# Merging three gated branches on VectorE and moving half of a weight split to GpSimd, in a decoder step on eight cores

## The chip, the cores and the metric

The kernel runs as one program on the 8 cores of a Trainium2 chip. The metric is the device time in microseconds of the slowest core. Each core has its own TensorE (matrix products), VectorE, ScalarE and GpSimd (elementwise work) and SyncE (which issues most of the transfers), with an on-chip memory (SBUF) and an accumulator memory (PSUM).

## What is computed

One layer of a hybrid decoder. A normalised input goes through one projection that feeds three branches (latent attention, a gated linear recurrence, cross-attention to memory tokens) and their gates. The part that the change touches is the end:

```python
o = jnp.stack([o_a * silu(z_a), o_b * silu(z_b), o_c * silu(z_c)], axis=2)
proj = jnp.einsum('btne,ned->btnd', o, w_branch)                  # three projections, 512 -> 1024
gate = sigmoid(g_raw).reshape(b, t, N_BRANCH, D_MODEL)
y = jnp.einsum('btd,de->bte', jnp.sum(gate * proj, axis=2), w_out)  # sum over the 3 branches, 1024 -> 1024
return x + y, ...
```

A final RMS norm follows. There are 1024 prompt tokens and 8 requests with 8 new tokens each; everything is in 32-bit floats.

## The kernel before

**Tiling.** Each core holds 136 tokens of its own (`OWN`: 128 of the prompt and 8 new ones). Features lie on the 128 partitions, tokens on the free axis; the 1024 model features are 8 blocks (`DC`). In the last stage `d` counts blocks of the merged vector, which is the input of the output projection, and `e` blocks of its result.

**Products in parts.** To keep the accuracy of 32-bit floats the kernel writes a factor as a rounded high part (type fp32r) and what is left, the low part. The output projection adds three products: high weights by the high and the low part of the merged vector, in one product of 2 x 136 columns (L2021), and low weights (bf16) by the merged vector in bf16, 136 columns (L2024).

**The last stage, engine by engine.** Every engine has an instruction queue of its own in program order; semaphores tie the queues together.

- SyncE loads the remaining blocks of the output weights `wo` (L1929) and the core's own tokens, and at the end stores the result in three pieces.
- TensorE projects the branches (`project_branch`, L1430), three per block d, eight blocks; from block 4 on it waits until the gating of block d - 4 has emptied the bank. It then forms the output products. For the `LEADING` 3 output blocks it takes d = 0 to 6 first and d = 7 afterwards; each product waits for the split of its d (`s_yl`), and each output block for the split of its weights (`s_wol`). The remaining five output blocks follow, with the sums of squares of the final norm in between (L2015).
- VectorE multiplies, for each d, the three projections (in PSUM) with their gates, 3 x 136 elements, into one of two buffers `term` (L1987), and then computes the low part of weight block d (L1989). It may refill a buffer when the merge two blocks back is done. Afterwards it adds the residual to the output blocks (L1993, L1995) and does most of the final norm.
- GpSimd takes the three gated terms and makes their sum in two additions (L1969, L1971), waits for ScalarE's rounding, and subtracts it: the split (L1973).
- ScalarE rounds the merged block to fp32r (L1950), copies it to bf16 (L1951) and then rounds weight block d + 2 (L1945); blocks 0 and 1 are rounded ahead of the loop. From weight block 4 on, the rounding waits until the split of block e - 4 has freed the place.

The loops over d on GpSimd and VectorE are, in short:

```python
# GpSimd
nc.gpsimd.tensor_tensor(yT[:, d, :], term[d % 2][:, 0, :], term[d % 2][:, 1, :], ALU.add)
nc.gpsimd.tensor_tensor(yT[:, d, :], yT[:, d, :], term[d % 2][:, 2, :], ALU.add)
nc.gpsimd.tensor_tensor(yParts[:, d, OWN:2 * OWN], yT[:, d, :], yParts[:, d, 0:OWN], ALU.subtract)
# VectorE
nc.vector.tensor_tensor(term[d % 2], branch_view(d), mergeGate[:, d], ALU.mult)
nc.vector.tensor_tensor(woLow[d], wo[d], woHigh[d], ALU.subtract)
```

Earlier stages have operations that the prediction reads for comparison: GpSimd's and VectorE's splits of other weights (L489, L236), VectorE's sum of two halves of a product bank (L930) and its products of one size after another (L1012).

Of the kernel before, what the change touches and what calls it, by code (L numbers as in the profile page):

```python
# [20 lines left out]
F32 = mybir.dt.float32  # L21
# [3 lines left out]
ALU = mybir.AluOpType  # L25
ACT = mybir.ActivationFunctionType
AX = mybir.AxisListType

CORES = 8
D, DC = 1024, 8  # L30
# [4 lines left out]
OWN = NEW + BLK  # L35
# [45 lines left out]
def build(nc, x_t, mem_t, x_own, w_all, w_own, w_mem, w_uq, w_uk, w_ukt, w_uv, w_branch, w_out, vectors,  # L81
# [3 lines left out]
    with ctx:  # L85
# [7 lines left out]
        def sem(name):  # L93
            sems.append(nc.alloc_semaphore(name))
            return sems[-1]
# [1322 lines left out]
        wo = [place.take(DC, 128) for _ in range(WO_EARLY)]  # L1418
# [455 lines left out]
        term = [work.take(BRANCHES, OWN) for _ in range(2)]  # L1874
        yT = work.take(DC, OWN)
# [6 lines left out]
        RAW_FREE = 4  # L1882
# [4 lines left out]
        woHigh = [rounded(f"output_weights_high{e}", high_places[e], DC, 128) for e in range(DC)]  # L1887
        woLow = [rounded(f"output_weights_low{e}", after_keep + DC * 64 * e, DC, 128, BF16) for e in range(DC)]
        assert DC * DC * 64 <= 8 * 512
        yParts = rounded("merged_parts", work.at, DC, 2 * OWN)  # L1890
# [8 lines left out]
        LEADING = 3  # L1899
        s_woh = sem("output_weights_rounded")  # L1900
        s_wol = sem("output_weights_split")
        s_yh = sem("merged_rounded")
        s_yl = sem("merged_split")
        s_yb = sem("merged_in_bf16")
# [1 line left out]
        s_xo = sem("own_tokens_loaded")  # L1906
        s_bp6 = sem("branch_projected")
        s_tm = sem("branches_gated")
        s_ya = sem("two_branches_added")
        s_y = sem("merged")  # L1910
        s_op = sem("output_projected")
        s_res = sem("residual_added")
# [4 lines left out]
        s_inv6 = sem("final_inverse")  # L1917
        s_fin = sem("final_ready")
        s_finp = sem("final_ready_by_pool")

        def last_norm(engine, e0, e1):
            scale = rstdR.unsqueeze(1).to_broadcast([128, e1 - e0, OWN])
# [2 lines left out]
        with nc.Block() as block:  # L1925
            @block.sync
            def _(sp):
                for e in range(WO_EARLY, DC):
                    sp.dma_start(wo[e], w_out[e]).then_inc(s_wo[e], 16)  # L1929
                sp.dma_start(xOwn, x_own).then_inc(s_xo, 16)  # L1930
                for n, (e0, e1, by_vector) in enumerate(LAST_STEPS):
                    if by_vector:
                        sp.wait_ge(s_fin, n + 1)
                    else:
                        sp.wait_ge(s_finp, 1)
                    sp.dma_start(y_out[:, e0:e1, :], yOut[:, e0:e1, :]).then_inc(s_yst, 16)
                sp.wait_ge(s_yst, 16 * len(LAST_STEPS))

            @block.scalar
            def _(act):  # L1940
                def weights_high(e):
                    act.wait_ge(s_wo[e], 16)
                    if e >= RAW_FREE:
                        act.wait_ge(s_wol, e - RAW_FREE + 1)
                    nc.scalar.copy(woHigh[e], wo[e]).then_inc(s_woh, 1)  # L1945
                weights_high(0)
                weights_high(1)
                for d in range(DC):
                    act.wait_ge(s_y, d + 1)
                    nc.scalar.copy(yParts[:, d, 0:OWN], yT[:, d, :]).then_inc(s_yh, 1)  # L1950
                    nc.scalar.copy(yBf[:, d, :], yT[:, d, :]).then_inc(s_yb, 1)  # L1951
                    if d + 2 < DC:
                        weights_high(d + 2)

                nc.scalar.activation(rstdR[:, 0:1], epsilon, ACT.Sqrt).then_inc(s_warm, 1)
                for e in range(DC):
                    act.wait_ge(s_res, e + 1)
                    nc.scalar.activation(squareR[:, e, :], res[:, e, :], ACT.Square).then_inc(s_sq6, 1)  # L1958
                    nc.scalar.activation(resG[:, e, :], res[:, e, :], ACT.Copy, scale=vec[:, V_FIN + e:V_FIN + e + 1])\
                        .then_inc(s_gain6, 1)  # L1960
                act.wait_ge(s_sum6, 1)
                act.wait_ge(s_warm, 1)
                nc.scalar.activation(rstdR, bank(6, n=OWN), ACT.Sqrt, scale=1.0 / D, bias=epsilon).then_inc(s_root6, 1)  # L1963

            @block.gpsimd
            def _(pool):
                for d in range(DC):
                    pool.wait_ge(s_tm, d + 1)
                    nc.gpsimd.tensor_tensor(yT[:, d, :], term[d % 2][:, 0, :], term[d % 2][:, 1, :], ALU.add).then_inc(s_ya, 1)  # L1969
                    pool.wait_ge(s_ya, d + 1)  # L1970
                    nc.gpsimd.tensor_tensor(yT[:, d, :], yT[:, d, :], term[d % 2][:, 2, :], ALU.add).then_inc(s_y, 1)  # L1971
                    pool.wait_ge(s_yh, d + 1)
                    nc.gpsimd.tensor_tensor(yParts[:, d, OWN:2 * OWN], yT[:, d, :], yParts[:, d, 0:OWN].bitcast(F32), ALU.subtract)\  # L1973
                        .then_inc(s_yl, 1)
                pool.wait_ge(s_inv6, 1)
                pool.wait_ge(s_gain6, DC)
                for e0, e1, by_vector in LAST_STEPS:
                    if not by_vector:
                        last_norm(nc.gpsimd, e0, e1).then_inc(s_finp, 1)

            @block.vector
            def _(dve):
                for d in range(DC):
                    dve.wait_ge(s_bp6, d + 1)
                    if d >= 2:
                        dve.wait_ge(s_y, d - 1)
                    nc.vector.tensor_tensor(term[d % 2], branch_view(d), mergeGate[:, d], ALU.mult).then_inc(s_tm, 1)  # L1987
                    dve.wait_ge(s_woh, d + 1)
                    nc.vector.tensor_tensor(woLow[d], wo[d], woHigh[d].bitcast(F32), ALU.subtract).then_inc(s_wol, 1)  # L1989
                dve.wait_ge(s_xo, 16)  # L1990
                for e in range(DC):
                    dve.wait_ge(s_op, e + 1)
                    nc.vector.tensor_tensor(res[:, e, :], bank(OUT_BANK[e % OUT_BANKS], n=OWN), xOwn[:, e, :], ALU.add).then_inc(s_half, 1)  # L1993
                    dve.wait_ge(s_half, e + 1)
                    nc.vector.tensor_tensor(res[:, e, :], bank(OUT_BANK[e % OUT_BANKS], at=OWN, n=OWN), res[:, e, :], ALU.add).then_inc(s_res, 1)  # L1995
                dve.wait_ge(s_root6, 1)
                nc.vector.reciprocal(rstdR, rstdR).then_inc(s_inv6, 1)  # L1997
                dve.wait_ge(s_inv6, 1)
                dve.wait_ge(s_gain6, DC)
                for e0, e1, by_vector in LAST_STEPS:  # L2000
                    if by_vector:
                        last_norm(nc.vector, e0, e1).then_inc(s_fin, 1)

            @block.tensor
            def _(pe):
                for d in range(DC):
                    pe.wait_ge(s_wb[d], 16 * BRANCHES)
                    if d >= 4:
                        pe.wait_ge(s_tm, d - 3)
                    for n in range(BRANCHES if d >= FILLED else 1):  # L2010
                        mm = project_branch(d, n)
                    mm.then_inc(s_bp6, 1)
                def final_sum(e):
                    pe.wait_ge(s_sq6, e + 1)
                    return nc.tensor.matmul(bank(6, n=OWN), ones, squareR[:, e, :], start=e == 0, stop=e == DC - 1)  # L2015
                def output_product(e, d0, d1):

                    out = bank(OUT_BANK[e % OUT_BANKS], n=2 * OWN)
                    for d in range(d0, d1):
                        pe.wait_ge(s_yl, d + 1)  # L2020
                        nc.tensor.matmul(out, woHigh[e][:, d, :], yParts[:, d, :], start=d == 0, stop=False, skip_group_check=True)  # L2021
                    for d in range(d0, d1):
                        pe.wait_ge(s_yb, d + 1)
                        mm = nc.tensor.matmul(out[:, 0:OWN], woLow[e][:, d, :], yBf[:, d, :], start=False, stop=d == DC - 1,  # L2024
                                              skip_group_check=True)
                    return mm

                for e in range(LEADING):
                    pe.wait_ge(s_wol, e + 1)
                    output_product(e, 0, DC - 1)  # L2030
                for e in range(LEADING):
                    output_product(e, DC - 1, DC).then_inc(s_op, 1)
                for e in range(LEADING, DC):
                    pe.wait_ge(s_wol, e + 1)
                    if e >= OUT_BANKS:
                        pe.wait_ge(s_res, e - OUT_BANKS + 1)
                    output_product(e, 0, DC).then_inc(s_op, 1)
                    final_sum(e - LEADING)
                final_sum(DC - 3)
                final_sum(DC - 2)  # L2040
                final_sum(DC - 1).then_inc(s_sum6, 1)
# [103 lines left out]
```

## Time and profile before

| | |
|---|---|
| median of 3 runs | 542.04 us (541.89 to 543.91) |
| the profiled execution, its own time | 542.84 us |
| its span, slowest core (core 6) | 541.0 us |
| spans of the eight cores | 531.0 to 541.0 us |
| mean granted clock of TensorE | 0.965 to 0.970 |

The span runs from the first to the last instruction of a core; the execution's time holds 1.84 us more. The profile is that of core 6. In its lists of instructions, PE is TensorE's products and PEld its weight loads, DVE is VectorE, ACT ScalarE, POOL GpSimd and SP SyncE; an entry such as L1973 is a line of the kernel. In brackets stands how long the engine had been idle before, and what ended the idle time. The granted clock is a share of TensorE's full speed.

### The profile page before, as it was taken

The numbers are of one execution on the slowest core, as the hardware profiler recorded it, in microseconds if no ns is written. First come the engines' busy times: TensorE is split into PE (matmuls) and PEld (weight loads), VectorE is DVE, ScalarE is ACT, GpSimd is POOL, SyncE is SP. The second block draws the span as 40 slices with busy tenths as digits, with TensorE's granted clock in tenths as the row PEclk, the third lists the DMA queues.
The fourth block names the chain that finished last, engine by engine and source line by source line (L and its number), as shares of the span: only waits on it lengthen the run. The fifth ranks groups of instructions, "written<-read, shape, count | busy, mean of one in ns | idle before, by whom it ended". The sixth has DMA issues, their size and how long they took to land. (4 is left out here: it accounts for less than half of the span.)

```text
span 541.0 us, 8608 instructions; the slowest of 8 cores (531.0 to 541.0 us)
## 1 busy us (share of the span) xinstructions
PE 495.3 (92%) x3635; PEld 442.5 (82%) x3635; DVE 315.0 (58%) x401; ACT 209.1 (39%) x311; POOL 115.0 (21%) x79
## 2 busy tenths in 40 slices
PE   4999999999999998778987999998999798999975
PEld 2888899999999997767977998897976467668864
DVE  4892400365333336598999997398725663343733
ACT  5852320122111116376743455284425423221542
POOL 0660071133000002140044530002004430001830
PEclk9999999999999999897996999998999899999978
DMA  8840052113100000896464566376505753801601
GB/s 225 292 130 22 1 156 73 45 41 123 74 39 0 1 1 0 269 294 218 166 233 157 164 213 214 113 225 193 148 0 176 262 171 86 280 1 32 244 0 42
DMA packets 23768, 69.32 MB, mean 128 GB/s; under 512 B 3153, under 2 KB 5489, under 8 KB 23601
## 3 DMA queue, kind: packets, MB, share of 16 engines
q1 hardware_dynamic: 22034, 63.53, 36.5%
q0 software_dynamic: 1408, 4.72, 2.7%
q8 instruction: 29, 0.48, 0.4%
q10 hardware_dynamic: 288, 0.52, 0.3%
q14 instruction: 9, 0.07, 0.0%
HBM read 65.42 MB, written 2.29 MB: 125 GB/s over the span
## 5 line engine op out<-in xcount | busy, mean ns | idle before, releaser
L236 DVE TENSOR_TENSOR own_weights_low<-sb,own_weights_high 128x1024 bf16<-128x1024 f32 x56 | 71.8, 1321 | 10.8 <-ACT own_weights_high L232 5.5
L232 ACT CAST own_weights_high<-sb 128x1024 fp32r<-128x1024 f32 x56 | 57.4, 1045 | 47.0 <-PE ps L1069 35.2
L1062 PE MATMUL ps<-own_h_parts,own_weights_high 128*128 128x272 f32 x384 | 62.5, 306 | 5.0 <-ACT own_weights_high L232 2.9
L1062 PEld LDWEIGHTS ps<-own_h_parts,own_weights_high 128*128 128x128 f32 x384 | 52.9, 197 | 6.5 <-issue 4.7
L552 PE MATMUL ps<-h_high,weights_high 128*128 128x344 f32 x264 | 44.0, 322 | 0.6 <-DVE sb L462 0.6
L552 PE MATMUL ps<-h_low,weights_high 128*128 128x344 f32 x264 | 43.5, 320 | 0.0
L384 ACT ACTIVATE sb<-sb 128x1032 f32<-128x1032 f32 x8 | 8.5, 1067 | 88.4 <-DVE sb L462 88.4
L552 PEld LDWEIGHTS ps<-h_high,weights_high 128*128 128x128 f32 x264 | 41.7, 188 | 0.9 <-DVE sb L462 0.8
L552 PEld LDWEIGHTS ps<-h_low,weights_high 128*128 128x128 f32 x264 | 42.0, 188 | 0.0
L552 PE MATMUL ps<-h_high,weights_low 128*128 128x344 f32 x240 | 39.6, 320 | 0.0
L462 DVE TENSOR_TENSOR sb<-ps,sb 128x1032 f32<-128x1032 f32 x8 | 9.9, 1233 | 48.7 <-PE ps L552 48.7
L552 PEld LDWEIGHTS ps<-h_high,weights_low 128*128 128x128 f32 x240 | 38.2, 188 | 0.0
L489 POOL TENSOR_TENSOR weights_low<-raw_weights,weights_high 128x1024 fp32r<-128x1024 f32 x10 | 28.2, 2830 | 37.7 <-ACT weights_high L328 37.7
L1069 PE MATMUL ps<-sb,own_weights_low 128*128 128x136 bf16 x384 | 32.0, 228 | 0.1
L920 POOL TENSOR_TENSOR sb<-sb 128x272 f32<-128x272 f32 x10 | 22.0, 2196 | 43.4 <-ACT sb L829 43.4
L498 PE MATMUL ps<-weights_high,h_high 128*128 128x512 f32 x72 | 20.5, 422 | 7.0 <-ACT weights_high L341 7.0
L1069 PEld LDWEIGHTS ps<-sb,own_weights_low 128*128 128x128 bf16 x384 | 23.3, 100 | 4.0 <-DVE own_weights_low L236 0.7
L930 DVE TENSOR_REDUCE sb<-ps 128x272 f32<-128x544 f32 x23 | 16.4, 714 | 13.5 <-PE ps L1069 13.4
L1430 PE MATMUL ps<-sb 128*128 128x136 f32 x192 | 23.5, 282 | 0.3 <-PEq L1709 0.3
L1430 PEld LDWEIGHTS ps<-sb 128*128 128x128 f32 x192 | 22.6, 190 | 1.1 <-issue 1.0
L498 PEld LDWEIGHTS ps<-weights_high,h_high 128*128 128x128 f32 x72 | 14.0, 199 | 10.7 <-ACT weights_high L341 7.0
L328 ACT CAST weights_high<-raw_weights 128x1024 fp32r<-128x1024 f32 x13 | 13.4, 1042 | 24.1 <-PE ps L552 21.5
(319 smaller groups left out, 945.9 us busy)
## 6 DMA issues: line engine op xcount, KB each, us to landing
sb<-w_own SPq DMA_DIRECT2D x48, 512.0 KB, 4.7
raw_weights<-w_all SPq DMA_DIRECT2D x14, 512.0 KB, 3.8
sb<-w_branch SPq DMA_DIRECT2D x24, 256.0 KB, 6.4
sb<-w_mem SPq DMA_DIRECT2D x8, 512.0 KB, 8.4
sb<-w_out SPq DMA_DIRECT2D x8, 512.0 KB, 7.8
tokens<-x_t SPq DMA_DIRECT2D x7, 516.0 KB, 11.4
raw_weights<-w_own SPq DMA_DIRECT2D x3, 512.0 KB, 3.4
sb<-w_uq SPq DMA_DIRECT2D x3, 512.0 KB, 6.2
```

What stands on the lines that cost most here:

```text
L232: nc.scalar.copy(ownHigh[k % PARTS], ring[k % RING]).then_inc(s_ohi, 1)
L236: engine.tensor_tensor(ownLow[k % PARTS], ring[k % RING], ownHigh[k % PARTS].bitcast(F32), ALU.subtract)\
L328: nc.scalar.copy(wHigh[b % SPLIT], raw[b % RAW]).then_inc(s_bh, 1)
L462: nc.vector.tensor_tensor(spans_of(f), three(0 if h else 3), spans_of(rstd), ALU.mult).then_inc(s_be, 1)
L489: nc.gpsimd.tensor_tensor(wLow[b % SPLIT], raw[b % RAW], high, ALU.subtract).then_inc(s_bl, 1)
L498: return nc.tensor.matmul(bank(VALUE_BANK[i]), x[c][:, t0:t0 + 128], flat(w[:, 4 * c:4 * c + 4, :]), start=start, stop=stop)
L552: mm = nc.tensor.matmul(bank(first + s, n=SPAN), w[:, c, :], x[c][:, SPAN * s:SPAN * s + SPAN], start=part == 0 and c == 0, stop=part == l ...
L920: nc.gpsimd.tensor_tensor(group_out(g), group_out(g), sigmoids[SILU.index(g) % 2], ALU.mult).then_inc(s_gp, 1)
L930: nc.vector.tensor_reduce(group_out(g), group_parts(g), AX.X, ALU.add).then_inc(s_gs, 1)
L1062: nc.tensor.matmul(out, ownHigh[k % PARTS][:, c, :], hParts[:, c, :], start=c == 0, stop=False, skip_group_check=True)
L1069: mm = nc.tensor.matmul(out[:, 0:OWN], ownLow[k % PARTS][:, c, :], hBf[:, c, :], start=False, stop=c == DC - 1, skip_group_check=True)
L1430: mm = nc.tensor.matmul(branch_view(d)[:, n, :], wb[BRANCHES * d + n][:, k, :], oT[:, 4 * n + k, :], start=k == 0, stop=k == 3, skip_group ...
```

## The change

VectorE takes the merge whole: after the gating of block d it sums the three terms with one `tensor_reduce` over a view in which the branch is the innermost axis (three elements that lie 136 elements apart), and, when ScalarE has rounded the block, it does the split. The weight splits of the even blocks stay on VectorE, between its sum and its split; those of the odd blocks become GpSimd's only work in this loop. There are two semaphores for weight splits in place of one, and ScalarE and TensorE wait for the one that their block needs.

```diff
+        s_wop = sem("output_weights_split_by_pool")
-        s_ya = sem("two_branches_added")
+        def split_by_pool(e):
+            return e % 2 == 1
+
+        def wait_split(eng, e):
+            eng.wait_ge(s_wop if split_by_pool(e) else s_wol, e // 2 + 1)
...
@@ ScalarE
                     act.wait_ge(s_wo[e], 16)
                     if e >= RAW_FREE:
-                        act.wait_ge(s_wol, e - RAW_FREE + 1)
+                        wait_split(act, e - RAW_FREE)
                     nc.scalar.copy(woHigh[e], wo[e]).then_inc(s_woh, 1)
...
@@ GpSimd
-                for d in range(DC):
-                    pool.wait_ge(s_tm, d + 1)
-                    nc.gpsimd.tensor_tensor(yT[:, d, :], term[d % 2][:, 0, :], term[d % 2][:, 1, :], ALU.add).then_inc(s_ya, 1)
-                    pool.wait_ge(s_ya, d + 1)
-                    nc.gpsimd.tensor_tensor(yT[:, d, :], yT[:, d, :], term[d % 2][:, 2, :], ALU.add).then_inc(s_y, 1)
-                    pool.wait_ge(s_yh, d + 1)
-                    nc.gpsimd.tensor_tensor(yParts[:, d, OWN:2 * OWN], yT[:, d, :], yParts[:, d, 0:OWN].bitcast(F32), ALU.subtract)\
-                        .then_inc(s_yl, 1)
+                for e in range(1, DC, 2):
+                    pool.wait_ge(s_woh, e + 1)
+                    nc.gpsimd.tensor_tensor(woLow[e], wo[e], woHigh[e].bitcast(F32), ALU.subtract).then_inc(s_wop, 1)
...
@@ VectorE
                     nc.vector.tensor_tensor(term[d % 2], branch_view(d), mergeGate[:, d], ALU.mult).then_inc(s_tm, 1)
-                    dve.wait_ge(s_woh, d + 1)
-                    nc.vector.tensor_tensor(woLow[d], wo[d], woHigh[d].bitcast(F32), ALU.subtract).then_inc(s_wol, 1)
+                    dve.wait_ge(s_tm, d + 1)
+                    nc.vector.tensor_reduce(yT[:, d, :], term[d % 2].rearrange("p n t -> p t n"), AX.X, ALU.add).then_inc(s_y, 1)
+                    if not split_by_pool(d):
+                        dve.wait_ge(s_woh, d + 1)
+                        nc.vector.tensor_tensor(woLow[d], wo[d], woHigh[d].bitcast(F32), ALU.subtract).then_inc(s_wol, 1)
+                    dve.wait_ge(s_yh, d + 1)
+                    nc.vector.tensor_tensor(yParts[:, d, OWN:2 * OWN], yT[:, d, :], yParts[:, d, 0:OWN].bitcast(F32), ALU.subtract)\
+                        .then_inc(s_yl, 1)
...
@@ TensorE (both loops over output blocks)
-                    pe.wait_ge(s_wol, e + 1)
+                    wait_split(pe, e)
```

## Rows read from the trace of the kernel before

**Rows 1.** The page: the span, and each engine's busy us, share and instructions.

```profile
span 541.0 us, 8608 instructions; the slowest of 8 cores (531.0 to 541.0 us)
...
PE 495.3 (92%) x3635; PEld 442.5 (82%) x3635; DVE 315.0 (58%) x401; ACT 209.1 (39%) x311; POOL 115.0 (21%) x79
```

**Rows 2.** The chain that ended last: start us, us, what.

```profile
517.43 0.48 POOL merged_parts L1973
...
517.95 0.59 PE ps L2021
```

**Rows 3.** Core 6 by stretches: busy us of each engine, granted clock, DMA.

```profile
511.50:518.00 6.50, 1.64 (x10) 1.01 (x8) 3.90 (x5) 3.43 (x8) 5.09 (x9) 0.93 0.00 0
518.00:524.00 6.00, 6.00 (x37) 5.65 (x37) 0.00 (x0) 2.00 (x4) 1.27 (x3) 0.51 0.00 0
524.00:528.00 4.00, 4.00 (x43) 3.75 (x41) 2.21 (x8) 2.31 (x8) 0.00 (x0) 1.00 0.00 0
```

**Rows 4.** Timeline of the merge: start us, duration us, engine, line, what.

```profile
496.72 2.00 ACT L1945 CAST output_weights_high<-sb 128x1024 fp32r<-128x1024 f32 x2 [16.15 <-PEq L1709]
...
497.94 0.58 DVE L1987 TENSOR_TENSOR sb<-ps,sb 128x408 f32<-128x408 f32 x1 [2.39 <-PE ps L1430]
...
499.58 0.57 DVE L1987 TENSOR_TENSOR sb<-ps,sb 128x408 f32<-128x408 f32 x1
...
500.07 1.21 DVE L1989 TENSOR_TENSOR output_weights_low<-sb,output_weights_high 128x1024 bf16<-128x1024 f32 x1
...
503.01 0.48 POOL L1971 TENSOR_TENSOR sb<-sb 128x136 f32<-128x136 f32 x1
...
503.13 1.43 DVE L1989 TENSOR_TENSOR output_weights_low<-sb,output_weights_high 128x1024 bf16<-128x1024 f32 x1 [0.84 <-ACT output_weights_high L1945]
...
503.91 1.00 POOL L1973 TENSOR_TENSOR merged_parts<-sb,merged_parts 128x136 fp32r<-128x136 f32 x1 [0.42 <-ACT merged_parts L1950]
...
505.42 1.33 POOL L1971 TENSOR_TENSOR sb<-sb 128x136 f32<-128x136 f32 x1
...
506.79 0.30 ACT L1950 CAST merged_parts<-sb 128x136 fp32r<-128x136 f32 x1 [1.80 <-POOL sb L1971]
...
507.17 0.47 POOL L1973 TENSOR_TENSOR merged_parts<-sb,merged_parts 128x136 fp32r<-128x136 f32 x1 [0.41 <-ACT merged_parts L1950]
...
507.20 1.04 ACT L1945 CAST output_weights_high<-sb 128x1024 fp32r<-128x1024 f32 x1
...
512.31 0.47 POOL L1973 TENSOR_TENSOR merged_parts<-sb,merged_parts 128x136 fp32r<-128x136 f32 x1 [0.42 <-ACT merged_parts L1950]
```

**Rows 5.** Timeline of earlier stages: VectorE beside GpSimd's splits of 128x1024.

```profile
97.22 2.40 POOL L489 TENSOR_TENSOR weights_low<-raw_weights,weights_high 128x1024 fp32r<-128x1024 f32 x1 [5.19 <-ACT weights_high L328]
...
97.31 1.23 DVE L453 TENSOR_TENSOR sb<-ps,sb 64x1032 f32<-64x1032 f32 x1
...
98.57 2.13 DVE L455 TENSOR_TENSOR sb<-sb 64x1032 f32<-64x1032 f32 x1
...
122.15 4.09 POOL L489 TENSOR_TENSOR weights_low<-raw_weights,weights_high 128x1024 fp32r<-128x1024 f32 x1 [7.20 <-ACT weights_high L328]
...
124.08 2.25 DVE L467 COPY sb<-sb 128x136 f32<-128x136 f32 x1
```

**Rows 6.** Groups by shape (busy us, mean ns), and one GpSimd operation's timeline row.

```profile
L1012 DVE TENSOR_TENSOR sb<-sb 128x136 f32<-128x136 f32 x1 | 0.3, 283 | 0.0
...
L930 DVE TENSOR_REDUCE sb<-ps 128x272 f32<-128x544 f32 x23 | 16.4, 714 | 13.5 <-PE ps L1069 13.4
...
L489 POOL TENSOR_TENSOR weights_low<-raw_weights,weights_high 128x1024 fp32r<-128x1024 f32 x10 | 28.2, 2830 | 37.7 <-ACT weights_high L328 37.7
...
19.78 2.01 POOL L481 TENSOR_TENSOR sb<-sb 128x1032 f32<-128x1032 f32 x1 [1.18 <-ACT sb L336]
```

**Rows 7.** Core 0 by stretches, the columns as in the third group.

```profile
509.00:512.00 3.00, 3.00 (x16) 2.77 (x17) 0.00 (x0) 2.00 (x4) 1.29 (x3) 0.50 0.00 0
512.00:514.00 2.00, 2.00 (x23) 1.94 (x22) 0.00 (x0) 0.00 (x0) 0.00 (x0) 0.84 0.00 0
```

More of the change, by code:

```diff
@@ L2033, in _ @@
                 for e in range(LEADING, DC):
-                    pe.wait_ge(s_wol, e + 1)
+                    wait_split(pe, e)
                     if e >= OUT_BANKS:
```

## The prediction, made before the change was run

> **What bounds the kernel now.** The page comes first: over the span of 541.0 us TensorE is busy 92%, VectorE 58% and GpSimd 21%, averages that say nothing of one stage [rows 1]. All the edited lines lie in the last stage, so the chain that ended last is what to read. There each of eight blocks d passes VectorE's gating, two additions on GpSimd, ScalarE's rounding and GpSimd's split. The last split that TensorE waits for is that of d = 6, which ends at 517.91; TensorE starts again at 517.95 and then has no gap up to the final norm [rows 2]. Block 7 is split later, and is needed only after the products of the three leading output blocks, so it has slack. The end of the kernel therefore moves with one moment, "split 6", plus whatever the clock does afterwards.
>
> The table by stretches shows what that wait costs. From 511.5 to 518, behind the branch projections, TensorE is busy 1.64 of 6.5 us. From 518 to 524 its granted clock is 0.51 (the 1.2 GHz level), after that 1.00 [rows 3]. Work from 517.95 to about 524.2 thus runs at half speed, about 3.1 us more than at the full clock.
>
> What sets the pace of the merge: split 2 ends at 507.64 and split 4 at 512.78, so two blocks take 5.14 us [rows 4]. The critical chain holds GpSimd's operations, which are short when undisturbed (0.47 to 0.48 us) but 1.00 and 1.33 us where VectorE's weight split of 1.2 to 1.4 us lies over them [rows 4].
>
> **Who blocks whom.** This decides the case. GpSimd's split at 503.91 ends 0.35 us behind VectorE's weight split (504.56), that is, it ran only after it. The other way round, VectorE's weight split at 503.13 meets GpSimd's addition (503.01 to 503.49), takes 1.43 instead of 1.21 us and ends 1.07 us behind it [rows 4]. With longer operations the rule is plain: the GpSimd split of 128x1024 at 97.22 ends at 99.62; VectorE's operation at 98.57, both of whose inputs lie in SBUF, takes 2.13 us and ends 1.08 us behind that. A VectorE operation at 97.31 with one input in PSUM keeps its 1.23 us. And a VectorE copy of 136 elements at 124.08 waits out GpSimd's split (2.25 us) [rows 5]. So a GpSimd operation holds back VectorE's SBUF operations for its whole length, not for a share of it, and PSUM operations not at all.
>
> The Trainium skill (SBUF — State Buffer, section "SBUF: two separate sides") states it the same way: a shared port pair is an exclusive lock held for the whole instruction, taken by a GpSimd operation or by a VectorE operation with two SBUF inputs or in a two-port mode. By that rule, the trace agrees, and the change puts its two longest lock holders against each other.
>
> **The change, part by part.**
>
> *Removed from the chain:* per block GpSimd's two additions and its split, 8 x 3 operations. *Added to VectorE:* one sum over three terms of 128x136 (it reads 408 elements) and one split of 136 elements per block. *Moved:* weight splits 1, 3, 5, 7 go to GpSimd. No DMA moves, ScalarE's order stays, TensorE's order stays.
>
> *Durations.* Gating 0.58 us [rows 4]. The split of 136 elements: 0.28 us, from the VectorE operation of that size. The sum isn't in the trace with an SBUF input. From 0.283 us for 136 and 0.714 us for a sum that reads 544 elements comes 0.139 us plus 1.056 ns an element, so 0.57 us for 408 [rows 6]. Bounds: 0.36 us if it read two elements at a time, 0.71 us if it cost as much as the 544 one. I take 0.57, since the row is the same operation, also adding parts that lie apart. Weight split on VectorE 1.21 us, alone [rows 4]. GpSimd's weight split in bf16 isn't there either; the same subtraction into another type takes 2.40 us undisturbed [rows 5] and 2.83 on the mean of ten, waits included; another GpSimd operation of that size took 2.01 [rows 6]. I take 2.39, the median of the ten, and keep 2.01 and 2.83. ScalarE's rounding takes 0.30 us and began 0.04 us after the addition it waited for; with a hand-over on either side I take 0.35 [rows 4]. From a ready sum to the end of the next weight rounding on ScalarE: 506.75 to 508.24, 1.49 us [rows 4]. Operations of one engine with no wait between them start some 0.08 us before the previous one ends (gating at 499.58, the weight split at 500.07 [rows 4]); behind a wait on the engine's own result I take 0.03 us after it, an estimate from that hand-over.
>
> The Trainium skill (Vector Engine (DVE) Microarchitecture Reference, section 5.2) says that a stream stepping to a far address at every element costs about 1.7 ns instead of 1.05 on SBUF, which would make an estimated 0.85 us of the sum; no row here shows it, the reading from PSUM pays nothing. By it the shift worked out below would be 0.9 us larger (the three odd sums that lie open) and the time 546.2 us.
>
> *The walk.* Gating 0 starts at 497.94 [rows 4]; the sum of block 0 is ready at 497.94 + 0.58 + 0.03 + 0.57 = 499.12. Weight block 1 is rounded at 498.72, the end of the two roundings from 496.72 [rows 4], so GpSimd holds from 498.74 to 501.13. VectorE's weight split 0, ready at 499.04, ends 1.07 behind that, at 502.20; its small split at 502.40; gating 1 at 502.90; sum 1 at 503.50.
>
> Now a pair, counted from the sum of an odd block: small split from 0.35 to 0.63, gating of the even block to 1.13, its sum to 1.73. VectorE's weight split could start at 1.65, but ScalarE has rounded the next odd weight block at 1.49, so GpSimd starts at 1.50 and ends at 3.89. The VectorE weight split ends at 3.89 + 1.07 = 4.96, the small split at 5.16, the next gating at 5.66, the next sum at 6.26. If VectorE won this close race, GpSimd would follow at about 2.7 and hold to 5.1, and the small split would end at about 5.2: the same. Without any hold the pair takes 4.16, and the even block's small split ends at 3.06.
>
> So sum 3 is at 509.76, sum 5 at 516.02, and split 6 at 516.02 + 5.16 = 521.18, against 517.90: **3.3 us later**. Four holds cost 8.3 us; the shorter chain gives back 5.0. Each pair is 6.26 where it was 5.14.
>
> *Behind it.* Block 7 is split about 2 us after block 6 and TensorE needs it 6 us after; covered. ScalarE's later roundings wait for weight splits that are over (split 1 at 501.1, split 2 and 3 before 508.5), so nothing. GpSimd's last weight split ends near 519.9, and TensorE comes to block 7 more than 10 us later. TensorE's projection of block 7 waits for gating 3 near 509.2, where it now starts it: a few tenths, inside its idle time. The output products and the tail are unchanged. The clock: after split 6 the low level lasted 6.2 us on this core, but core 0 resumed at about 509 and had 0.50 up to 512 and 0.84 from 512 to 514, so its low level ended near 512.6, after 3.6 us [rows 7]. Such a spell costs half its length, so this can move the end by some 1.3 us; I add nothing.
>
> The profiled execution took 542.84 us, 1.84 more than its span; it becomes 546.1. It stands 0.8 above the median of the runs, 542.04, so the median becomes 542.04 + 3.3 = **545.3 us**.
>
> **Rivals.** A measurement of this kernel tells about 0.5% (2.7 us) from no change.
>
> *The port is no obstacle* (other side, 0.10): GpSimd's holds fall into gatings, sums and the wait for ScalarE, or do not hold VectorE. Then pairs take 4.16, split 6 ends at 499.12 + 2.43 + 2 x 4.16 + 3.06 = 512.9, 5.0 us sooner, TensorE hardly idles and the slow stretch (3.1) goes too: 534 to 537 us. It turns at holds of 1.25 us in place of 2.1. For it: gating in PSUM isn't held. Against: only 1.15 us of a block lie free of the port, and GpSimd is released just as VectorE's own weight split comes up.
>
> *The cost is smaller than a measurement shows* (0.32): GpSimd's split takes 2.01 (four times 0.38 less, so +1.8), or the clock's return gives back 1.3 us: 543.8 or 544.0, and 542.5 with both. For it: core 0's clock. Against: the operation of 2.01 is not the same one; the subtraction took 2.40.
>
> *The cost is larger, same side:* GpSimd at 2.83 gives four times 0.44 more, +5.1, 547.1; a sum at 0.71 adds 0.4, at 0.36 takes off 0.6; the clock may add 1.3.
>
> **Numbers.** The forecast's mechanism (VectorE and GpSimd take turns, split 6 later) has 0.90 altogether; 0.58 of it lies over 0.5%, 0.32 within. Its own range is 542.5 to 548.4 (547.1 and 1.3). The 8-in-10 range is 541.9 to 548.4: the 0.10 on the fast side is left out, and some 0.05 at the top; its low end lies 0.6 under that of the mechanism, what a faster sum would give. Faster 0.10, same 0.32, slower 0.58.
>
> **What would show it.** Right: GpSimd's four splits at 2.4 us, longer where VectorE came first; VectorE's even weight splits at 3 us instead of 1.2 to 1.4, the sum at 0.57; pairs of 6.3 us; split 6 over 23 us behind gating 0 (20.0 before), TensorE idle longer before it. Wrong: weight splits on VectorE still at 1.2 us, pairs near 4.2, or TensorE at the full clock throughout; then the port is not the cause. A sum that is itself held by GpSimd would show at over 2 us.

## The result and the profile after

The changed kernel is slower: 546.73 us in the median of 16 runs against 542.49 us for the kernel before, and by the ratio 1.0070 (95% interval 1.0054 to 1.0087), which is 3.8 us at 542.49. The forecast was 3.3 us (0.6%), slower, in the range 541.9 to 548.4. A few executions of the changed kernel were disturbed and don't count in the ratio.

The page of the changed kernel, now from core 5, whose span is the longest:

```profile
span 543.4 us, 8600 instructions; the slowest of 8 cores (535.9 to 543.4 us)
...
PE 492.8 (91%) x3635; PEld 439.8 (81%) x3635; DVE 323.4 (60%) x413; ACT 209.3 (39%) x311; POOL 108.0 (20%) x59
```

VectorE is busy 323.4 us where it was 315.0, GpSimd 108.0 where it was 115.0 [rows 1]. Neither difference tells anything of the end. The chain that ended last does (start us, us, what):

```profile
510.09 0.62 DVE sb L1990
510.71 0.41 DVE output_weights_low L1993
511.11 2.73 issue
513.84 0.29 DVE merged_parts L1995
...
520.19 0.30 DVE merged_parts L1995
...
520.53 0.59 PE ps L2028
```

Before, the last link ahead of the output products was GpSimd's small split [rows 2]. Now that is VectorE's (L1995, until 520.48), and ahead of it stand pieces called "issue" of 2.73 us and the like: time in which the chain waits for nothing that semaphores show. The timeline of core 5 says what that is (L1988 gating, L1990 the sum, L1993 VectorE's weight split, L1995 its small split, L1975 GpSimd's weight split):

```profile
496.77 0.58 DVE L1988 TENSOR_TENSOR sb<-ps,sb 128x408 f32<-128x408 f32 x1 [2.39 <-PE ps L1430]
497.38 0.62 DVE L1990 TENSOR_REDUCE sb<-sb 128x136 f32<-128x408 f32 x1
497.62 2.36 POOL L1975 TENSOR_TENSOR output_weights_low<-sb,output_weights_high 128x1024 bf16<-128x1024 f32 x1 [57.77 <-ACT output_weights_high L1951]
497.92 3.14 DVE L1993 TENSOR_TENSOR output_weights_low<-sb,output_weights_high 128x1024 bf16<-128x1024 f32 x1
...
504.15 1.22 DVE L1993 TENSOR_TENSOR output_weights_low<-sb,output_weights_high 128x1024 bf16<-128x1024 f32 x1
...
504.44 3.15 POOL L1975 TENSOR_TENSOR output_weights_low<-sb,output_weights_high 128x1024 bf16<-128x1024 f32 x1 [4.46 <-ACT output_weights_high L1951]
...
505.29 2.46 DVE L1995 TENSOR_TENSOR merged_parts<-sb,merged_parts 128x136 fp32r<-128x136 f32 x1
...
508.27 0.62 DVE L1990 TENSOR_REDUCE sb<-sb 128x136 f32<-128x408 f32 x1
...
510.09 0.62 DVE L1990 TENSOR_REDUCE sb<-sb 128x136 f32<-128x408 f32 x1
510.46 2.37 POOL L1975 TENSOR_TENSOR output_weights_low<-sb,output_weights_high 128x1024 bf16<-128x1024 f32 x1 [2.88 <-ACT output_weights_high L1951]
510.63 3.29 DVE L1993 TENSOR_TENSOR output_weights_low<-sb,output_weights_high 128x1024 bf16<-128x1024 f32 x1
...
513.84 0.29 DVE L1995 TENSOR_TENSOR merged_parts<-sb,merged_parts 128x136 fp32r<-128x136 f32 x1
...
514.65 0.62 DVE L1990 TENSOR_REDUCE sb<-sb 128x136 f32<-128x408 f32 x1
...
517.01 3.25 DVE L1993 TENSOR_TENSOR output_weights_low<-sb,output_weights_high 128x1024 bf16<-128x1024 f32 x1
...
520.19 0.29 DVE L1995 TENSOR_TENSOR merged_parts<-sb,merged_parts 128x136 fp32r<-128x136 f32 x1
...
520.53 0.59 PE L2028 MATMUL ps<-merged_parts,output_weights_high 128*128 128x272 f32 x1 [3.93 <-DVE merged_parts L1995]
```

From 510.46 GpSimd works for 2.37 us, to 512.83. VectorE's weight split comes 0.17 us later, is recorded with 3.29 us in place of 1.21 [rows 4] and ends at 513.92, 1.09 us behind GpSimd: it did its whole work after GpSimd's. In the pair ahead of it the order is the other one: the weights of block 2 had come late from memory, so ScalarE rounded block 3 late, VectorE won (504.15, 1.22 us), GpSimd followed (3.15 us), and then VectorE's small split paid (505.29, 2.46 us). The two orders cost nearly the same: this second one occurs on cores 1 and 5 only, where split 6 ends 23.7 us behind gating 0, against 23.6 on the other six. Sum 3 ends at 508.89 and sum 5 at 515.27: 6.38 us a pair where two blocks took 5.14 before [rows 4]. From gating 0 (496.77) to the end of split 6 (520.48) it is 23.7 us; it was 20.0 [rows 2, 4]. Before, it was 20.0 us on seven cores and 20.5 on one.

The stretches of core 5 after the projections, with busy us of PE, PEld, DVE, ACT and POOL, granted clock and DMA:

```profile
511.50:518.00 6.50, 1.39 (x6) 0.65 (x4) 6.06 (x8) 2.67 (x6) 2.49 (x2) 0.83 0.00 0
518.00:520.50 2.50, 0.00 (x0) 0.00 (x0) 2.50 (x3) 0.00 (x0) 1.19 (x1) 0.50 0.00 0
520.50:526.50 6.00, 5.97 (x37) 5.62 (x37) 1.39 (x3) 2.00 (x4) 0.00 (x0) 0.54 0.00 0
526.50:530.00 3.50, 3.50 (x34) 3.25 (x32) 2.21 (x8) 2.10 (x8) 0.00 (x0) 1.00 0.00 0
```

These answer to [rows 3]: TensorE is idle for longer before split 6 (it does nothing from 518 to 520.5) and after it works through its spell at 0.54 to 526.5, as long as the one before. From there on nothing differs: from TensorE's return to the end of its last product 17.0 us pass on this core, 17.2 on core 6 before. So the later split 6 reaches the end in full.

### The profile page after: what moved, and what is told of

It is laid out like the page before. It is cut to its first block and busy times, and to the rows that moved or that the text cites. A ratio compares the mean times of both kernels' runs of the same rounds, so it can differ in the third digit from the quotient of the medians.

```text
span 543.4 us, 8600 instructions; the slowest of 8 cores (535.9 to 543.4 us)
## 1 busy us (share of the span) xinstructions
PE 492.8 (91%) x3635; PEld 439.8 (81%) x3635; DVE 323.4 (60%) x413; ACT 209.3 (39%) x311; POOL 108.0 (20%) x59
## 5 line engine op out<-in xcount | busy, mean ns | idle before, releaser
L236 DVE TENSOR_TENSOR own_weights_low<-sb,own_weights_high 128x1024 bf16<-128x1024 f32 x56 | 70.7, 1300 | 10.7 <-PEq L290 5.3
L1062 PE MATMUL ps<-own_h_parts,own_weights_high 128*128 128x272 f32 x384 | 61.3, 303 | 6.0 <-ACT own_weights_high L232 2.8
L1062 PEld LDWEIGHTS ps<-own_h_parts,own_weights_high 128*128 128x128 f32 x384 | 51.8, 192 | 7.6 <-issue 4.6
L498 PE MATMUL ps<-weights_high,h_high 128*128 128x512 f32 x72 | 20.5, 422 | 7.7 <-ACT weights_high L341 7.7
L1430 PE MATMUL ps<-sb 128*128 128x136 f32 x192 | 23.8, 282 | 0.8 <-DVE sb L1988 0.5
L1430 PEld LDWEIGHTS ps<-sb 128*128 128x128 f32 x192 | 22.6, 190 | 1.8 <-issue 1.7
L1975 POOL TENSOR_TENSOR output_weights_low<-sb,output_weights_high 128x1024 bf16<-128x1024 f32 x4 | 10.2, 2555 | 69.1 <-ACT output_weights_high L1951 69.1
```

The source lines that it names most:

```text
L236: engine.tensor_tensor(ownLow[k % PARTS], ring[k % RING], ownHigh[k % PARTS].bitcast(F32), ALU.subtract)\
L498: return nc.tensor.matmul(bank(VALUE_BANK[i]), x[c][:, t0:t0 + 128], flat(w[:, 4 * c:4 * c + 4, :]), start=start, stop=stop)
L1062: nc.tensor.matmul(out, ownHigh[k % PARTS][:, c, :], hParts[:, c, :], start=c == 0, stop=False, skip_group_check=True)
L1430: mm = nc.tensor.matmul(branch_view(d)[:, n, :], wb[BRANCHES * d + n][:, k, :], oT[:, 4 * n + k, :], start=k == 0, stop=k == 3, skip_group ...
L1975: nc.gpsimd.tensor_tensor(woLow[e], wo[e], woHigh[e].bitcast(F32), ALU.subtract).then_inc(s_wop, 1)
```

## The experiments

All are compared with the kernel before on the same chip. Four of them (all weight splits on VectorE, the other phase, half a hold, weight splits deferred with the merge on VectorE) shared a chip on which that kernel took 547.23 us in the median; the other four shared one on which it took 542.54 us. So times are read as ratios, and places in the trace from gating 0.

**All weight splits on VectorE, none on GpSimd.** The merge stays on VectorE. Beside the line below, GpSimd's loop goes, and every wait for a weight split takes VectorE's semaphore.

```diff
         def split_by_pool(e):
-            return e % 2 == 1
+            return False
```

> The changed kernel, but VectorE does all eight weight splits and GpSimd none in this loop. Theory (VectorE and GpSimd take turns on SBUF): without GpSimd's holds each block takes 2.49 us on VectorE (gating 0.58, sum 0.62, weight split 1.21, small split 0.29, less overlaps), the weight splits stay at 1.21 us, and split 6 ends 6 x 2.49 + 2.57 = 17.5 us behind gating 0, against 20.0 in the kernel before and 23.7 in the changed one: some 2.5 us faster than before, about 540 us, a little more if the clock returns sooner. Rival (VectorE simply has too much work now, the holds are shade): four more weight splits on VectorE make the changed kernel worse, split 6 at 27 us or more, about 550 us.

Measured: ratio 0.9914 (0.9893 to 0.9935), 542.44 us. More work for VectorE, and the kernel is faster than both others. The timeline of its slowest core:

```profile
515.47 0.58 DVE L1985 TENSOR_TENSOR sb<-ps,sb 128x408 f32<-128x408 f32 x1
516.08 0.62 DVE L1987 TENSOR_REDUCE sb<-sb 128x136 f32<-128x408 f32 x1
516.62 1.21 DVE L1990 TENSOR_TENSOR output_weights_low<-sb,output_weights_high 128x1024 bf16<-128x1024 f32 x1
517.75 0.29 DVE L1992 TENSOR_TENSOR merged_parts<-sb,merged_parts 128x136 fp32r<-128x136 f32 x1
517.96 0.57 DVE L1985 TENSOR_TENSOR sb<-ps,sb 128x408 f32<-128x408 f32 x1
```

A block takes 2.49 us (515.47 to 517.96), the weight split 1.21, and split 6 ends 17.5 us behind gating 0 on that core (17.5 to 18.6 over all). VectorE's amount of work is not the cause. That the gain is 4.7 us and not 2.5 goes with TensorE's part: from its return to its last product 14.5 us pass on cores 3, 4 and 7 (7 is the slowest core), where the control below has 16.0 to 17.2. On these three cores the granted clock of this stretch was 1.00 from the start. The other five took 14.8 to 16.6 us. The expectation had "a little more" for the clock and no number.

**The same work, another phase.** One wait is added, so that GpSimd's hold starts behind the even block's split.

```diff
                 for e in range(1, DC, 2):
                     pool.wait_ge(s_woh, e + 1)
+                    pool.wait_ge(s_yl, e)
```

> The changed kernel with one wait more: GpSimd's weight split e begins only when the merge of block e - 1 is split. The work is the same on each engine, only its phase differs. Theory: the hold of 2.36 us then lies over the gating, the sum and the wait for ScalarE of the odd block, which do not need the port, and holds back only the small split, by 0.73 us in place of 2.1; a pair takes 5.0 us, split 6 ends 3 x 5.03 + 2.57 = 17.7 us behind gating 0, some 2.3 us faster than before, about 540 us. Rival (VectorE has too much work): nothing changes against the changed kernel, 546 us. Rival (sum of the engines' work on one port decides): VectorE's and GpSimd's SBUF operations are the same, so the pair stays at 6.3 us.

Measured: ratio 0.9924 (0.9905 to 0.9943), 543.70 us. In its trace:

```profile
509.44 1.22 DVE L1994 TENSOR_TENSOR output_weights_low<-sb,output_weights_high 128x1024 bf16<-128x1024 f32 x1
...
510.78 0.57 DVE L1989 TENSOR_TENSOR sb<-ps,sb 128x408 f32<-128x408 f32 x1
511.01 2.36 POOL L1976 TENSOR_TENSOR output_weights_low<-sb,output_weights_high 128x1024 bf16<-128x1024 f32 x1 [3.21 <-ACT output_weights_high L1951]
511.39 0.62 DVE L1991 TENSOR_REDUCE sb<-sb 128x136 f32<-128x408 f32 x1
...
512.38 1.15 DVE L1996 TENSOR_TENSOR merged_parts<-sb,merged_parts 128x136 fp32r<-128x136 f32 x1 [0.37 <-ACT merged_parts L1956]
...
513.46 0.57 DVE L1989 TENSOR_TENSOR sb<-ps,sb 128x408 f32<-128x408 f32 x1
...
514.59 1.22 DVE L1994 TENSOR_TENSOR output_weights_low<-sb,output_weights_high 128x1024 bf16<-128x1024 f32 x1
```

GpSimd holds from 511.01 to 513.37. Gating (from PSUM, 0.57) and the sum (0.62) run beside it undisturbed; the small split at 512.38 takes 1.15 us instead of 0.30 and is all that pays; the weight splits at 509.44 and 514.59 take 1.22. The pair is 5.15 us (509.44 to 514.59), where 5.0 was expected; split 6 ends 18.0 to 19.3 us behind gating 0, where 17.7 was. Not one operation was taken away. That the sum reads SBUF and isn't held shows that not every SBUF operation of VectorE waits.

**Half a hold.**

```diff
-                    nc.gpsimd.tensor_tensor(woLow[e], wo[e], woHigh[e].bitcast(F32), ALU.subtract).then_inc(s_wop, 1)
+                    nc.gpsimd.tensor_tensor(woLow[e][:, 0:4, :], wo[e][:, 0:4, :], woHigh[e][:, 0:4, :].bitcast(F32), ALU.subtract).then_inc(s_wop, 1)
...
-                        mm = nc.tensor.matmul(out[:, 0:OWN], woLow[e][:, d, :], yBf[:, d, :], start=False, stop=d == DC - 1,
+                        mm = nc.tensor.matmul(out[:, 0:OWN], woLow[e - 1 if e % 2 and d >= 4 else e][:, d, :], yBf[:, d, :], start=False, stop=d == DC - 1,
```

> The changed kernel with GpSimd's weight splits on half of the block (512 of 1024 elements); for the odd output blocks TensorE reads the other half of the low part from the even neighbour, so the odd output blocks lack half their own low part. Theory: each of four holds shrinks from 2.36 to about 1.27 us, split 6 ends 23.7 - 4 x 1.09 = 19.3 us behind gating 0, and the kernel is back at the time before (within 1 us): the break-even of the prediction at holds of 1.25 us. Rival (VectorE has too much work): no change, 546 us.

Measured: ratio 0.9991 (0.9972 to 1.0010), no difference from the kernel before. The two groups of weight splits (duration ns min/median/max):

```profile
L1975 POOL TENSOR_TENSOR output_weights_low<-sb,output_weights_high x4: 1264/1271/1278, 503.2 to 519.1; 128x512 bf16<-128x512 f32 x4
```

```profile
L1993 DVE TENSOR_TENSOR output_weights_low<-sb,output_weights_high x4: 2053/2184/2210, 503.5 to 519.3; 128x1024 bf16<-128x1024 f32 x4
```

GpSimd's take 1.27 us, and VectorE's 2.18: 1.27 less 0.3 on top of 1.21, still one after the other. Split 6 ends 19.0 to 19.6 us behind gating 0 on seven cores, 20.6 on one, against 20.0; on most cores that is 0.4 to 1.0 us sooner, too little for the times to show. The expectation took the prediction's break-even of 1.25 us for the length of GpSimd's operation. In the prediction it is what one hold costs the chain, beside 2.1 us for the whole hold (5.0 us shared by four). Against 15.5 us with next to no hold (the next run), four half holds cost 3.5 to 4.1 us, so one costs 0.9 to 1.0: a little under the break-even, and the times fit that without fixing where it lies.

**Next to no hold.** The same two lines with `[:, 0, 0:8]` in place of `[:, 0:4, :]` on GpSimd, and all low parts of the odd output blocks taken from the even neighbour. Like the run before it, this kernel leaves out part of the low products, so it is no candidate for use.

> The changed kernel with GpSimd's four weight splits cut to 8 elements (the odd output blocks take the low part of their even neighbour), so that its holds all but vanish while VectorE's work stays. Theory (turns on the port): pairs of 1.81 + 2.49 = 4.30 us, split 6 at 3 x 4.30 + 2.57 = 15.5 us behind gating 0, 8 us sooner than in the changed kernel and 4.5 sooner than before: 0.8 to 1.2% faster than before. Rival (VectorE's new sum and small split are the cost): split 6 stays at 23 us.

Measured: ratio 0.9904 (0.9879 to 0.9928), 537.29 us. Split 6 ends 15.5 us behind gating 0 on two cores and up to 17.2 on the others. What is late there is another thing, which the expectation had left out. On the slowest core:

```profile
502.02 1.05 ACT L1951 CAST output_weights_high<-sb 128x1024 fp32r<-128x1024 f32 x1 [2.44 <-DMA sb<-w_out]
502.98 0.30 ACT L1956 CAST merged_parts<-sb 128x136 fp32r<-128x136 f32 x1
...
503.31 0.30 DVE L1995 TENSOR_TENSOR merged_parts<-sb,merged_parts 128x136 fp32r<-128x136 f32 x1 [1.78 <-ACT merged_parts L1956]
```

ScalarE sat idle for 2.44 us until the weights of block 2 had arrived, and since the rounding of those weights stands ahead of the rounding of merged block 1 in its queue, block 1's small split waited 1.78 us for it.

**The second half of the change alone.** The kernel before, its merge on GpSimd, which also takes the odd weight splits.

```diff
                         .then_inc(s_yl, 1)
+                    if d % 2 == 0:
+                        pool.wait_ge(s_woh, d + 2)
+                        nc.gpsimd.tensor_tensor(woLow[d + 1], wo[d + 1], woHigh[d + 1].bitcast(F32), ALU.subtract).then_inc(s_wop, 1)
...
-                    dve.wait_ge(s_woh, d + 1)
-                    nc.vector.tensor_tensor(woLow[d], wo[d], woHigh[d].bitcast(F32), ALU.subtract).then_inc(s_wol, 1)
+                    if d % 2 == 0:
+                        dve.wait_ge(s_woh, d + 1)
+                        nc.vector.tensor_tensor(woLow[d], wo[d], woHigh[d].bitcast(F32), ALU.subtract).then_inc(s_wol, 1)
```

> The kernel before with the second half of the change alone: GpSimd keeps the merge and takes the odd weight splits too, each behind the merge of the even block. Theory: three GpSimd operations of a block take 1.9 us with the waits, twice that and 2.36 for the weight split is 6.2 us a pair, up to 7.4 where VectorE's even weight split lies over it, so split 6 ends 21 to 25 us behind gating 0 (20.0 before). Rival (relieving VectorE is what matters): below 20 us.

Measured, one profiled run: 545.79 us, split 6 at 24.6 us behind gating 0 on every core, at the upper end of what was expected. The kernel before took 541.15 to 543.62 us on this chip. So the move of weight splits to GpSimd loses by itself (by the trace of every core; the time is that of one run), and the move of the merge to VectorE gains by itself (the first experiment).

**The kernel before again, as a control.**

> The kernel before, unchanged, profiled on the chip of the runs beside it: a control for granted clocks. Expected by every theory: split 6 ends 20.0 us behind gating 0.

Measured: 542.00 us, split 6 at 20.0 to 20.6 us. The granted clocks of its slowest core, core 3:

```profile
500.00:512.50 12.50, 12.50 (x94) 12.50 (x93) 8.35 (x10) 7.22 (x15) 10.04 (x15) 0.83 0.68 246
517.20:520.00 2.80, 2.80 (x15) 2.65 (x15) 0.00 (x0) 1.83 (x4) 1.30 (x3) 0.50 0.00 0
520.00:524.00 4.00, 4.00 (x30) 3.66 (x28) 0.24 (x1) 0.16 (x1) 0.00 (x0) 0.62 0.00 0
524.00:528.00 4.00, 4.00 (x42) 3.88 (x42) 2.43 (x10) 2.31 (x8) 0.00 (x0) 1.00 0.00 0
```

**Weight splits deferred, the merge on VectorE.** The first three output blocks need weight splits 0, 1 and 2 only; the others can wait until the merge is over. `split_weights(e)` stands for the wait and the subtraction that the removed lines held; blocks 3 to 5 follow the merge, 6 and 7 the first two residuals.

```diff
-                    if not split_by_pool(d):
-                        dve.wait_ge(s_woh, d + 1)
-                        nc.vector.tensor_tensor(woLow[d], wo[d], woHigh[d].bitcast(F32), ALU.subtract).then_inc(s_wol, 1)
+                    if d < LEADING:
+                        split_weights(d)
...
+                for e in range(LEADING, 6):
+                    split_weights(e)
                 dve.wait_ge(s_xo, 16)
...
+                    if e < 2:
+                        split_weights(e + 6)
...
-                    if d + 2 < DC:
+                    if d + 2 < DC - 1:
                         weights_high(d + 2)
+                weights_high(DC - 1)
```

> VectorE does everything, but only weight splits 0, 1 and 2 stay in the merge loop, since the first three output blocks need no others; 3, 4, 5 follow behind block 7, 6 and 7 behind the first residuals; ScalarE's rounding of weight block 7 moves behind the loop. Theory: the blocks take 2.49 us three times and then 1.81 us, split 6 ends at 14.8 us behind gating 0, about when TensorE's projections end (13.7), so TensorE hardly idles and its clock need not fall: 5.2 us from the earlier split and up to 3.1 us from the clock, 534 to 537 us. Rival (the start of the output products is not what ends the kernel): under 2 us.

Measured: ratio 0.9902 (0.9881 to 0.9924), 541.51 us: 0.0098 x 547.23 = 5.4 us less than the kernel before. It beats both kernels, and its ratio is the lowest of the versions that compute everything, though its interval overlaps those of the other three. Split 6 ends 14.8 to 15.9 us behind gating 0. Its chain on the slowest core:

```profile
501.41 17.18 PE ps L1430 x128
518.59 0.97 PE ps L2032 x7
519.57 0.51 PE ps L2035 x7
```

and the stretches of that core, the columns as above:

```profile
505.00:518.00 13.00, 13.00 (x98) 13.00 (x96) 10.54 (x20) 7.78 (x16) 0.00 (x0) 0.83 0.84 262
518.00:524.00 6.00, 6.00 (x56) 5.69 (x55) 5.27 (x8) 3.06 (x6) 0.00 (x0) 0.86 0.00 0
```

TensorE goes from its projections (L1430) into the output products without a gap: nothing of the merge is on the chain of this core any more. The gain lies at the lower end of the expectation's 5.2 to 8.3 us. What holds it there is, by this trace, the clock. The expectation had the projections end 13.7 us behind gating 0; at 0.83 they end 16.0 us behind it on this core, and 14.9 to 16.0 over all. The 0.50 spell is gone, but the output products start at 0.86: from the first low product (L2035) to the end of the three leading blocks they take 4.26 us, where a core at the full clock in the first experiment took 3.91.

**The same deferral, the merge left on GpSimd.** The same edits on the kernel before; VectorE starts the deferred splits after the small split of block 6.

> The kernel before, merge still on GpSimd, with the weight splits 3 to 7 deferred behind the merge loop on VectorE (as in the kernel that deferred them with the merge on VectorE, which came out 1.0% faster than before). Theory: from block 3 on nobody contests the port, a block takes 0.48 + 0.48 + 0.30 + 0.47 us and the hand-overs, 1.9 us; split 6 ends 9.7 + 4 x 1.9 = 17.3 us behind gating 0, so 2.6 us sooner than before, about 0.5% faster. That would put half of the other kernel's gain on the deferral and half on the engine of the merge. Rival (the merge on VectorE is what gains): no change against before.

Measured: ratio 0.9923 (0.9892 to 0.9954), 537.59 us; split 6 at 16.3 to 16.5 us on all cores. The deferral alone brings most of the 1.0%, as the merge on VectorE alone did (0.9914); the two gains don't add up. The intervals of the two deferred versions overlap, and they ran on different chips, so which engine should do the merge is not settled by the times. By the traces the merge on VectorE brings split 6 up to 1.7 us sooner, but in both versions TensorE hardly waits for it.

## Why the prediction was right

- **The path.** The end follows split 6 and the merge ahead of it: in all runs where split 6 moved, TensorE's return moved with it, until TensorE went from the projections into the output products without a wait (most cores of the two deferred versions, three with next to no hold). Right.
- **Taking turns on the port.** The main step. On core 5 three of VectorE's four weight splits take 3.14 to 3.29 us (3 forecast) and three of GpSimd's 2.34 to 2.37 (2.39 forecast); the fourth of each is the pair in which VectorE came first. Then there is the run in another phase, with the same work, whose ratio to the kernel before is 0.9924 where the changed kernel's is 1.0070. Right, and shown by taking the hold away, halving it and shifting it.
- **The pair.** 6.38 us against 6.26; split 6 at 23.6 to 23.7 us against 23.24, 3.6 to 3.7 later than before against 3.3. One term that was short is the sum, 0.62 us and not 0.57, three times on the path to split 6: 0.15 of the 0.3 to 0.5 us. The rest is hand-overs, such as GpSimd's start 1.57 us behind a sum (510.46 behind 508.89) and not 1.50, and on core 5 the pair in the other order. The estimate from the Trainium skill (Vector Engine (DVE) Microarchitecture Reference, section 5.2), 0.85 us, did not hold here: 0.62 us less 0.139 fixed is 1.18 ns an element. The figure of 1.7 ns that it was worked out from was measured there on an operation with two sources; the sum has one.
- **The race.** Both orders occurred, and cost the same within 0.1 us, as worked out.
- **What lies behind.** Block 7, ScalarE's waits and the last weight split cost nothing. TensorE waited 0.53 us for gating 3 within its idle time, as forecast.
- **The clock.** Nothing was added for it, and TensorE took as long after its return on the slowest core (17.0 us) as before (17.2).
- **Rivals.** "The port is no obstacle" is refuted by VectorE's weight splits of over 3 us. "Smaller than a measurement shows" is out by the interval, though the distance to it was small: 0.54% at the lower end, with the line drawn at 0.5%. The break-even forecast, at holds that cost 1.25 us each, is bracketed and not located: with whole holds (23.6 us less 15.5, over four: 2.0 us each) the kernel is slower, at 0.9 to 1.0 it takes the same time within 0.3%.

## What to carry to other kernels

Before work is shared out between VectorE and GpSimd, look in the trace for what each takes beside the other: in these traces a GpSimd operation and a VectorE operation with two inputs in SBUF run one after the other, and each waits for the whole of the other. An engine that is only 20% busy is then no free engine. What helps is the phase (put the hold over PSUM reads, sums and waits) or the order: keep in the loop only what the first consumer needs, and do the rest when nobody waits.

## What the runs showed beyond that

- The sum reads and writes SBUF, and GpSimd's operation beside it does not hold it (0.62 us beside 2.36), while a copy in SBUF had been held [rows 5]. The prediction's "SBUF operations" was too wide by that much; nothing in its sum hung on it, and its count of 1.15 us of a block that lie free of the port (gating and sum) had it right.
- While TensorE was busy without a gap in the projections, the granted clock was 1.00 on core 6 of the kernel before, but 0.83 on core 3 of the control, the same kernel on another chip. It is no matter of the chip alone: cores 2 and 3 of the kernel before had 0.81 from 500 to 505 us of their own spans, the other six 1.00. That is neither of the two levels, 1.2 and 2.4 GHz. The deferred version, whose TensorE never rested, has 0.86 from 518 to 524, where its output products run, so part of its gain was taken back. What brings it on stays open: the control has it in its projections too.
- In the last stage the weights from memory come close to the path: ScalarE waited up to 3.2 us for such a block, in a queue where the merge waits behind it. With all weight splits on VectorE, the whole spread of split 6 (17.5 to 18.6 us) arises between the small splits of blocks 0 and 1, where that wait lies.
